# A depthwise convolution on TensorE: two time phases per matmul, results regrouped by DMA, placed between the halves of the values

**Trace summary.** The page is one execution under the profiler, slowest core; times in us unless marked ns, Lnnn a source line. Parts: engine busy times, 40 slices in busy tenths (PEclk is TensorE's granted clock), DMA queues, the critical chain, the costliest instruction groups (busy, mean ns, idle before and its releaser), DMA issues.

```text
span 1552.4 us, 28791 instructions; the slowest of 8 cores (1544.4 to 1552.4 us)
## 1 busy us (share of the span) xinstructions
PE 1466.6 (94%) x9088; PEld 700.5 (45%) x9088; DVE 714.6 (46%) x1101; ACT 693.7 (45%) x1198; POOL 370.8 (24%) x476
## 2 busy tenths in 40 slices
PE   3896785999999999999999999999999999999997
PEld 1343332445544454444544455444544445444543
DVE  2464533535435543535535354345435355353533
ACT  3445542446532564335524455325544355334631
POOL 3012212104220322204231142303322042311323
PEclk9998988999999999999999999999999999999999
DMA  9997999874749566784557646485566846586451
GB/s 276 360 319 248 302 327 317 273 221 141 237 123 308 160 197 191 251 284 138 189 184 254 213 151 224 130 292 169 190 201 195 269 137 201 164 272 204 135 177 55
DMA packets 174818, 336.85 MB, mean 217 GB/s; under 512 B 19536, under 2 KB 52432, under 8 KB 174672
## 3 DMA queue, kind: packets, MB, share of 16 engines
q1 hardware_dynamic: 174672, 335.00, 67.3%
HBM read 257.59 MB, written 41.94 MB: 193 GB/s over the span
## 4 chain that ended last, share of the span: by engine, by line
PE 85%; DMA 9%; SPq 2%; DVE 1%; issue 1%; ACT 1%; POOL 0%; POOLq 0%; DVEq 0%; ACTq 0%
PE ps_pb L317 44%; PE ps_pb L366 14%; DMA sb_wf<-w 9%; PE ps_pb L492 7%; PE ps_pb L473 7%; PE ps_pb L386 7%; PE ps_pb L454 1%; PE ps_pb L446 1%; PE ps_pb L440 1%; PE ps_pb L437 1%; DMA sb_U<-x 1%; PE ps_pb L331 1%; SPq L1286 1%; PE ps_pb L399 1%; SPq L1270 0%
## 5 line engine op out<-in xcount | busy, mean ns | idle before, releaser
L317 PE MATMUL ps_pb<-sb_hT,sb_wn 128*128 128x512 bf16 x2144 | 490.0, 382 | 14.7 <-ACT sb_big L639 4.8
L317 PEld LDWEIGHTS ps_pb<-sb_hT,sb_wn 128*128 128x128 bf16 x2144 | 208.0, 98 | 259.8 <-issue 26.3
L317 PE MATMUL ps_pb<-sb_hT,sb_wf 128*128 128x512 bf16 x928 | 210.6, 379 | 0.0
L1206 POOL TENSOR_TENSOR sb_U<-sb_U,sb_FP 128x512 f32<-128x512 f32 x64 | 93.5, 1492 | 476.4 <-DVE sb_FP L918 476.4
L366 PE MATMUL ps_pb<-sb_wn,sb_hT 128*128 128x512 bf16 x704 | 165.5, 391 | 19.8 <-ACT sb_wn L592 11.8
L317 PEld LDWEIGHTS ps_pb<-sb_hT,sb_wf 128*128 128x128 bf16 x928 | 89.9, 98 | 104.9 <-issue 1.3
L1175 POOL TENSOR_TENSOR sb_yb<-sb_FP 128x512 bf16<-128x512 f32 x64 | 81.1, 1268 | 210.4 <-DVE sb_FP L997 210.4
L1161 POOL TENSOR_SCALAR sb_Rbf<-sb_Tst,sb_gar 128x256 bf16<-128x256 f32 x128 | 78.6, 632 | 201.8 <-DVE sb_Tst L965 201.8
L366 PEld LDWEIGHTS ps_pb<-sb_wn,sb_hT 128*128 128x128 bf16 x704 | 69.8, 100 | 108.8 <-issue 32.4
L776 ACT ACTIVATE sb_FP<-ps_pb 128x512 f32<-128x512 f32 x64 | 38.1, 596 | 140.2 <-PE ps_pb L317 140.2
L492 PE MATMUL ps_pb<-sb_wn,sb_yb 128*128 128x512 bf16 x368 | 86.5, 387 | 12.4 <-POOL sb_yb L1175 8.4
(11 more groups left out here) (120 smaller groups left out, 1944.8 us busy)
## 6 DMA issues: line engine op xcount, KB each, us to landing
sb_wn<-w_b SPq DMA_DIRECT2D x442, 256.0 KB, 3.4
sb_wf<-w_b SPq DMA_DIRECT2D x230, 256.0 KB, 4.0
sb_wf<-w SPq DMA_DIRECT2D x88, 512.0 KB, 11.1
sb_big<-sb_u SPq DMA_DIRECT2D x256, 135.0 KB, 3.1
w_b<-sb_wn SPq DMA_DIRECT2D x96, 256.0 KB, 10.9
sb_U<-x SPq DMA_DIRECT2D x34, 512.0 KB, 4.8
out<-sb_U SPq DMA_DIRECT2D x32, 512.0 KB, 7.9
sb_xa<-x SPq DMA_DIRECT2D x30, 512.0 KB, 4.7
```

The costliest lines, as they stand in the source:

```text
L317: i = e.matmul(pb[b][:], lhsT=wap[:, kc * 128:(kc + 1) * 128], rhs=src[:, kc, :], start=(kc == 0), stop=(kc == 7))
L1206: e.tensor_tensor(out=U1[:, c, :], in0=U1[:, c, :], in1=FP[:, MU, :], op=ALU.subtract).then_inc(g_ln, 1)
```

**Timings so far.**

| what | value |
|---|---|
| measured time, median of three | 1554.31 us |
| span of the profiled execution, slowest core | 1552.4 us (cores: 1544.4 to 1552.4) |
| TensorE busy in it | 1466.6 us, 94% |
| VectorE, ScalarE, GpSimd busy | 46%, 45%, 24% |
| share of TensorE on the chain that ended last | 85% |
| time of all packets of SyncE's queue, over 16 DMA engines | 67.3% of the span |
| copy of `u` to `u4`, 135 KB, median from issue to landing | 3.1 us |
| weight block to `wn`, 256 KB, median from issue to landing | 3.4 us |
| one ScalarE eviction of a convolution block, 128x512 | 0.69 us |

**Reference program.**

```python
h = rms_norm(x, norm_g[l])
proj = h @ w_in[l]            # c_val, c_gate, c_z, q, k, v, g_lr, g_r, m_conv, m_gla
# convolution branch
u = u_val * jax.nn.sigmoid(u_gate)
u = lax.conv_general_dilated(u, conv_w[:, None, :], window_strides=(1,), padding=[(30, 0)],
        dimension_numbers=('NWC', 'WIO', 'NWC'), feature_group_count=1024) + conv_b   # 31 taps
u = jax.nn.silu(layer_norm(u, ln_g, ln_b))      # over the 1024 channels
y_conv = (u * jax.nn.silu(z)) @ w_proj
# merge with the GLA branch
y = jax.nn.sigmoid(m_conv) * y_conv + jax.nn.sigmoid(m_gla) * y_gla
x = rms_norm(x + y @ w_out[l], final_g)
```

**Modification.** The glu result is stored as even and odd tokens. Eight transfers for two blocks make `u8`: 16 channels with 8 shifts on the 128 partitions. A matmul has 32 output rows, 16 channels by 2 time phases, and 256 columns, each standing for two tokens; a block is two passes of 4 rounds of 4 such matmuls. The block then lies in the bank with channels and phases mixed, so ScalarE evicts it in two halves to a staging buffer in `xa`, and two transfers for each two blocks (`regroup`, 256 KB each) bring it to `U1`. The squares are taken from `U1`, after all eight evictions. Later readers take the tokens in the order of phases. The convolution moves from behind the values to between their halves; `conv_sums` goes among the second half and the first projection of q. `conv_means` multiplies by one operand (high and low part packed) in place of two. The staging buffer has two places, so blocks 4 to 7 wait for the regrouping of blocks 0 to 3.

```diff
 def conv(t, c):
-    q.wait_ge(s_u4[c], 64 * (t + 1))
-    open_bank(b, a_cs, nth(t, 8, c))
-    for j in range(8):
-        for g in range(4):
-            i = e.matmul(pb[b][32 * g:32 * g + 32, :], lhsT=wap[:, g * 256 + j * 32:g * 256 + j * 32 + 32],
-                         rhs=u4[:, c, g, 4 * j:4 * j + 512], start=(j == 0), stop=(j == 7),
-                         tile_position=(0, 32 * g))
+    q.wait_ge(s_u8[c // 2], 128 * (t + 1))
+    open_bank(b, a_cu, nth(t, 8, c))
+    for r in range(2):
+        for j in range(4):
+            for g in range(4):
+                k = (4 * r + g) * 128 + j * 32
+                i = e.matmul(pb[b][32 * g:32 * g + 32, 256 * r:256 * r + 256], lhsT=wap[:, k:k + 32],
+                             rhs=u8[:, c // 2, 2 * (4 * r + g) + c % 2, 4 * j:4 * j + 256], start=(j == 0), stop=(j == 3),
+                             tile_position=(0, 32 * g))
     i.then_inc(p_cm, 1)
 def values(t, half):
     for s in range(4):
+        if half == 1 and s >= 2:
+            conv_sums(t, s - 2)
...
 def conv_means(t):
...
-        q.wait_ge(a_hi, t + 1)
-        e.matmul(pb[b][:], lhsT=sel[:, k, :], rhs=HL[:, 0, :], start=True, stop=False)
         q.wait_ge(d_lo, t + 1)
-        i = e.matmul(pb[b][:], lhsT=sel[:, k, :], rhs=HL[:, 1, :], start=False, stop=True)
+        i = e.matmul(pb[b][:], lhsT=sel[:, k, :], rhs=HL[:, 1, :], start=True, stop=True)
...
     values(t, 0)
+    for c in range(8):
+        conv(t, c)
     values(t, 1)
-    for c in range(8):
-        conv(t, c)
-        if c in (2, 4, 6):
-            conv_sums(t, c // 2 - 1)
+    conv_sums(t, 2)
     for h in range(8):
...
         if h == 0:
             conv_sums(t, 3)
-        if h == 1:
+        if h == 2:
             conv_means(t)
 # ScalarE
+def conv_evict(t, c):
+    q.wait_ge(p_cm, nth(t, 8, c))
+    if c >= 4:
+        q.wait_ge(s_rm[c // 2 - 2], 32 * (t + 1))
+    for r in range(2):
+        i = e.activation(out=stg[:, c // 2 % 2, r, c % 2, :], in_=pb[b][:, 256 * r:256 * r + 256],
+                         func=AF.Identity, scale=0.5, bias=pp[:, 40 + 2 * c + r:41 + 2 * c + r])
+    i.then_inc(a_cu, 1)
+def conv_square(t, c):
+    q.wait_ge(s_rm[c // 2], 32 * (t + 1))
...
+    e.activation(out=HP[:, 4 * (c // 2 % 2) + 2 * (c % 2) + 1, :], in_=U1[:, c, :],
+                 func=AF.Square).then_inc(a_cs, 1)
...
 # SyncE
-    for g in range(4):
-        e.dma_start(out=u4[g::4, c, :, 0:540], in_=u[:, c, g:g + 540]).then_inc(s_u4[c], 16)
+    for g in range(8):
+        e.dma_start(out=u8[g::8, k, :, 0:268],
+                    in_=u[:, 2 * k:2 * k + 2, g % 2, g // 2:g // 2 + 268]).then_inc(s_u8[k], 16)
+def regroup(t, k):
+    q.wait_ge(a_cu, nth(t, 8, 2 * k + 1))
...
+    for g in range(2):
+        e.dma_start(out=U1[:, 2 * k:2 * k + 2, 256 * g:256 * g + 256],
+                    in_=stg[g::2, k % 2, :, :, :].rearrange("p r c n -> p (r c) n")).then_inc(s_rm[k], 16)
...
+    for k in range(4):
+        regroup(t, k)
+        load_weights(t, U_CONV(2 * k + 2) - 1)
```

More of the change, by code:

```diff
@@ L23 @@
 U_CV = lambda c: 2 * c + 1
-U_V = lambda half: 16 + 4 * half
-U_CONV = lambda c: 24 + c
+U_V = lambda half: 16 + 12 * half
+U_CONV = lambda c: 20 + c
 U_Q = lambda h: 32 + h
@@ L46, in is_conv @@
 def is_conv(u):
-    return 24 <= u < 32
+    return U_CONV(0) <= u < U_CONV(8)
 def stored_in(u):
@@ L169, in build_nc @@
         Gf = sb("Gf", [128, D], F32)
-        pp = sb("pp", [128, 40], F32)
+        pp = sb("pp", [128, 56], F32)
         gw2 = sb("gw2", [128, 512], BF16)
@@ L178, in build_nc @@
         hT = sb("hT", [128, 2, 8, T], BF16)
-        u = sb("u", [128, 8, 544], BF16)
+        u = sb("u", [128, 8, 2, 272], BF16)
         big = sb("big", [128, 8 * 4 * 544], BF16)
-        u4 = big[:].rearrange("p (c b t) -> p c b t", c=8, b=4)
+        u8 = big[:].rearrange("p (k m n) -> p k m n", k=4, m=16)
         aconv = big[:, 0:4096].rearrange("p (c t) -> p c t", c=8)
@@ L210, in build_nc, with phases, halves @@
         cst = sgr[:].rearrange("p s t -> p (s t)").bitcast(F32)
-        taps = cst[:, 1024:1280].rearrange("p (c k) -> p c k", c=8)
-        delta = cst[:, 1280:1312]
+        taps = cst[:, 1024:1536].rearrange("p (c k q) -> p c k q", c=8, q=2)
+        delta = cst[:, 1536:1552]
+        uh = u[:].rearrange("p c q n -> p (c q) n")
+        stg = xa[:].rearrange("p s (r c n) -> p s r c n", r=2, c=2)
+        def phases(ap):
+            return ap.rearrange("p (n q) -> p q n", q=2)
+        def halves(ap):
+            return ap.rearrange("p (q n) -> p q n", q=2)
         W = Weights(n_tiles)
@@ L262, in build_nc @@
         s_out = [sem("o%d" % i) for i in range(4)]
-        s_u4 = [sem("u4s%d" % i) for i in range(8)]
+        s_u8 = [sem("u8s%d" % i) for i in range(4)]
+        s_rm = [sem("rm%d" % i) for i in range(4)]
         def unit_done(t, uid):
@@ L268, in unit_done @@
                 return (p_cv if uid % 2 else p_cg), nth(t, 8, uid // 2)
-            if uid < 24:
-                return p_v, nth(t, 8, 4 * ((uid - 16) // 4) + 3)
+            if uid < 20:
+                return p_v, nth(t, 8, 3)
+            if uid < 28:
+                return p_cm, nth(t, 8, uid - 20)
             if uid < 32:
-                return p_cm, nth(t, 8, uid - 24)
+                return p_v, nth(t, 8, 7)
             if uid < 40:
@@ L511, in tensor_program @@
                 values(t, 0)
-                values(t, 1)
                 for c in range(8):
                     conv(t, c)
-                    if c in (2, 4, 6):
-                        conv_sums(t, c // 2 - 1)
+                values(t, 1)
+                conv_sums(t, 2)
                 for h in range(8):
@@ L638, in filler @@
                     q.wait_ge(p_cz, nth(t, 8, i))
-                    e.activation(out=aconv[:, i, :], in_=pb[b][:], func=AF.Silu).then_inc(a_cz, 1)
+                    e.activation(out=halves(aconv[:, i, :]), in_=phases(pb[b][:]), func=AF.Silu).then_inc(a_cz, 1)
                 else:
@@ L651, in o_evict, with v_evict @@
                              scale=pp[:, 25:26]).then_inc(a_ot, 1)
+            def conv_evict(t, c):
+                b = conv_bank(c)
+                q.wait_ge(p_cm, nth(t, 8, c))
[7 more added lines that the diff above has]
+                q.wait_ge(s_rm[c // 2], 32 * (t + 1))
+                if c >= 4:
+                    q.wait_ge(p_st, nth(t, 4, c // 2 - 2))
+                elif t > 0:
+                    q.wait_ge(d_on, nth(t - 1, 4, 3))
+                else:
+                    q.wait_ge(d_bc, 8)
+                    q.wait_ge(g_cst, 7)
+                e.activation(out=HP[:, 4 * (c // 2 % 2) + 2 * (c % 2) + 1, :], in_=U1[:, c, :],
+                             func=AF.Square).then_inc(a_cs, 1)
+            def v_evict(t, s):
+                q.wait_ge(p_v, nth(t, 8, 4 + s))
+                e.activation(out=vT[:, s, 512:1024], in_=pb[value_bank(4 + s)][:], func=AF.Copy).then_inc(a_v, 1)
             def ln_silu(t, c):
@@ L708, in scalar_program @@
                 e.activation(out=gar[:], in_=gar[:], func=AF.Exp, scale=-1.0 / 16.0).then_inc(a_ex, 1)
[L709 to L715, removed]
+                for s in range(4):
+                    casts(t, U_V(0) + s)
@@ L731, in scalar_program @@
-                    e.activation(out=HP[:, 4 * (c // 2 % 2) + 2 * (c % 2) + 1, :], in_=pb[b][:], func=AF.Square,
-                                 scale=0.5, bias=pp[:, c:c + 1]).then_inc(a_cs, 1)
+                    conv_evict(t, c)
+                casts(t, U_V(1))
+                conv_square(t, 0)
+                conv_square(t, 1)
+                casts(t, U_V(1) + 1)
+                conv_square(t, 2)
+                conv_square(t, 3)
+                v_evict(t, 1)
+                casts(t, U_V(1) + 2)
@@ L733, in scalar_program @@
+                conv_square(t, 4)
+                conv_square(t, 5)
+                casts(t, U_V(1) + 3)
+                conv_square(t, 6)
+                conv_square(t, 7)
+                v_evict(t, 3)
                 q.wait_ge(p_st, nth(t, 4, 3))
-                if t > 0:
-                    q.wait_ge(p_fs, t)
-                e.activation(out=HL[:, 0, :], in_=pb[4][:], func=AF.Copy).then_inc(a_hi, 1)
+                e.activation(out=HL[:, 0, :], in_=pb[4][:], func=AF.Copy, scale=pp[:, 36:37]).then_inc(a_hi, 1)
@@ L835, in conv_weights @@
                     q.wait_ge(s_ws[W.slot[g]], 16 * W.stores_before[g])
-                e.tensor_tensor(out=slot(g).rearrange("p (k m) -> p k m", k=32),
-                                in0=taps[:, c, :].unsqueeze(2).to_broadcast([128, 32, 32]),
-                                in1=delta.unsqueeze(1).to_broadcast([128, 32, 32]), op=ALU.mult).then_inc(d_bc, 1)
+                e.tensor_tensor(out=slot(g).rearrange("p (k m q) -> p k m q", k=32, q=2),
+                                in0=taps[:, c, :, :].unsqueeze(2).to_broadcast([128, 32, 16, 2]),
+                                in1=delta.unsqueeze(1).unsqueeze(3).to_broadcast([128, 32, 16, 2]),
```

(99 more changed lines are left out.)

17 lines of the change are left out of this document (2 added, 15 removed).

**Effect.** The kernel now needs 5.4% more time.

The changed kernel takes 1642.74 us (median of four runs; 1639.97 us without the longest of them, 1823.29 us) against 1555.08 us for the kernel before, run beside it: the ratio is 1.0538, 95% interval 1.0487 to 1.059. It is slower by some 85 us (1639.97 less 1555.08), where 30 us less was forecast. In some executions, whatever the kernel, one die ran at a lower granted clock; ratios, differences and the times of the experiments leave these out, the longest of the four runs with them, and where a profile comes from such an execution, a core of the other die is read.

The account below looks back on a forecast made before the run. The prediction took TensorE to bound the kernel where the change acts. 7.3 us less per tile, 51 us in seven tiles, minus 3 to 4 us of waits per tile, left some 30 us: 1524 us, range 1502 to 1550.

Parts of the forecast that it names:

- land about 3 us later: Last copies of u in a tile: issued until 863.1 us, landing about 3 us later, wanted at about 866, no slack.
- the shorter pieces: Copies of u in the glu: twice as many, shorter pieces in a stage where DMA is already 94% busy.
- 3 to 4 us of waits a tile: TensorE's waits for copies of u and for sums after regrouping, 3 to 4 us per tile, taken off the gain.
- the forecast 7.3 us of shorter convolution and means: TensorE per tile: convolution 6.9 us less, with two fewer matmuls of 0.22 us in the means 7.3 us.
- The gain: Convolution on TensorE: halved columns, 27 ns a matmul with four side by side, 7.2 us a tile for 14.1.
- The other side named: Convolution stays 14.1 us at a 55 ns floor per matmul, sums wait 2 to 3 us: about 1572 us; slower, chance 0.10.
- 1 to 3 us early: Squares come after all evictions, blocks 4 to 7 wait for regrouping: TensorE reaches the sums 1 to 3 us too early.
- forecast gain of 30 us: Whole kernel: about 4 us left in each of seven tiles and little in the first, some 30 us.

**Why the prediction was wrong.**

The prediction was 1524 us, faster by 30; the kernel takes 1642.74 us (1639.97 without the longest of four runs), a ratio of 1.0538 to the kernel before: slower by some 85 us.

**The main cause: where the copies of the glu result land.** The new layout, 16 channels by 8 shifts, makes each copy land in 16 partitions, every eighth; the old one, 32 channels by 4 shifts, in 32, every fourth. In every eighth partition a piece of 1080 B keeps a DMA engine busy for 90 ns, in every fourth for 50 ns, at equal length, count and source. The changed kernel's copies landed 6.9 us after their issue in place of 3.1, the queue that issues them ran until 22.3 us after the glu in place of 9.7, and TensorE waited 70.2 us in all for them. With the landing set back to every fourth partition, and nothing else changed, the kernel took 1588.62 us: 51 of the 85 us (the shifts then lie in wrong places, so this is a time and no kernel to use). With the landing of the old kernel narrowed to every eighth, and each block waiting for the copies of its pair, that one rose to 1600.48 us, by 46 us. It is which partitions, not how many: whole rows landing in 32 partitions in a row took 89.9 ns a piece and 1627.59 us in one run.

**The step that failed: "land about 3 us later".** The prediction let the last copies be issued until 9.7 us after the glu's end, as in the old kernel, and land 3 us later, about when the convolution wants them. Both times were carried over to copies with another set of destination partitions. The prediction saw the shorter pieces and that DMA was 94% busy in the glu, and allowed 3 to 4 us of waits a tile. In the tile read they came to 16.0 us (1.22 + 8.06 + 5.57 for copies, 0.33 and 0.77 after them), and the last two blocks began 29.3 us after the glu's end. The shorter pieces, which the prediction named and I took for the cause at first, are not it: with rows of 1080 B again and the landing as in the change the time was 1638.1 us.

**The waits cost more than their length.** After 8.06 and 5.57 us of standing still TensorE's granted clock was 0.50, and each 64 matmuls took 3.60 us and not 1.93: 3.3 us more in that tile. With the 16.0 us, and less the forecast 7.3 us of shorter convolution and means, that is 12.0 us of the 13.5 us by which the tile grew (193.8 for 180.3 us). The rest is not accounted for. The prediction had no term for the clock.

**The gain was sized rightly.** The prediction gave 27 ns a matmul of 256 columns with four side by side, and a tile's convolution 7.2 us for 14.1. With the landing spread, at full clock, 192 of them took 5.49 us, 28.6 ns each, with weight loads hidden. The other side named, a floor of 55 ns a matmul, fell: such a time was seen only at half clock (3.60 us for 64, 56 ns). That way to the other side also had TensorE wait 2 to 3 us a tile for the sums; slower did come true, but mainly through the waits for copies.

**The waits for the sums were sized too low, and lay hidden.** The prediction let TensorE reach the sums over the channels, which the layer norm needs, 1 to 3 us early in a tile. In the changed kernel, which reaches them late anyway, it waited 17.1 us for them in all, 2 us a tile and within that; with the copies landing fast it waited 39.9 us, 5 us a tile, since ScalarE squares only after all eight evictions, and the later ones wait for the regrouping. Leaving the regrouping out of the changed kernel gave only 17 us, barely clear of noise if at all; with the landing spread as well it gave 45 us (1588.62 to 1543.44). In the same way, spreading the landing gave 51 us with the regrouping and 80 us without it (1623.42 to 1543.44). With both changed the time is below that of the kernel before, ratio 0.994 (0.9916 to 0.9964), some 9 us: these two account for the loss, though not for all of the forecast gain of 30 us. That last kernel has its shifts in wrong places and leaves the regrouping out, so it shows the causes and not a gain to be had; a layout that lands in every fourth partition and multiplies the right data was not built.

**What stays open.** The place between the halves of the values seems to make the first cause worse: in the old place slow copies made TensorE wait 14.9 us and not 70. But the convolution there is also twice as long, and the place alone was not moved back in the changed kernel, so its share isn't measured.

**What to carry to other kernels.**

When a layout changes which partitions a copy within SBUF lands in, its time must be taken anew, even if bytes, pieces and transfers stay the same; the sign in the profile is a DMA share that rises while the GB/s fall. A chain of copies that is hidden today has a length: if the work that hides it is halved and moved ahead, set each copy's landing against the new time at which it is wanted. Where two waits lie one behind the other, taking one away alone shows too little of either.

**What the runs showed of the hardware.**

- Copies from one SBUF tile to another: 1080 B pieces took 49.9 ns of a DMA engine into 32 partitions, every fourth; 90.3 ns into 16, every eighth; 89.9 ns into 32 in a row. I had expected the number of pieces or of partitions to set it.
- Into the same 32 partitions, every fourth, pieces of half the length (536 B) took 29.4 ns for 50.2; into 16, every eighth, 51.5 for 90.3.
- Weight loads of 32 columns stay hidden behind 256 columns with four matmuls side by side: 28.6 ns a matmul, where 512 columns took 55 ns.
- TensorE's granted clock read 0.83 in the mean over 7.8 us of a wait and 0.50 (1.2 GHz) for the 3.60 us of work behind it.
